# Hybrid diffusion layer on eight cores: modulation weights requested one tile later, neighbour queries moved to the second tile, weight conversions spaced on four semaphores

**Profile.** How to read it: one execution, slowest core, us unless ns; L and a number is a source line. 1 busy time by engine, 2 the same in 40 slices (tenths; PEclk the granted TensorE clock), 3 DMA queues, 4 the chain that set the end, 5 groups by cost and what they waited for, 6 DMA issues and landing times.

```text
span 2948.5 us, 67558 instructions; the slowest of 8 cores (2939.6 to 2948.5 us)
## 1 busy us (share of the span) xinstructions
PE 2674.3 (91%) x23618; PEld 1478.2 (50%) x23618; DVE 1405.2 (48%) x3444; ACT 1765.3 (60%) x2543; POOL 543.0 (18%) x1080
## 2 busy tenths in 40 slices
PE   1798999898989999999999989999999999998998
PEld 1443444444455556455656545555545565653443
DVE  1553534645655532465542355543236554235654
ACT  2332434435388888368987548887845898753222
POOL 2332421314401001030000130000103111002121
PEclk9899999999999999999999999999999999999999
DMA  9999999899977323643333661332373334245463
GB/s 188 207 201 190 207 203 235 171 233 186 241 157 155 127 91 120 222 141 111 100 125 104 190 214 64 109 119 83 115 234 130 109 102 137 95 144 172 150 214 107
DMA packets 181970, 457.40 MB, mean 155 GB/s; under 512 B 18268, under 2 KB 103036, under 8 KB 159112
## 3 DMA queue, kind: packets, MB, share of 16 engines
q1 hardware_dynamic: 118168, 403.28, 44.3%
q0 software_dynamic: 63472, 49.81, 13.8%
HBM read 434.53 MB, written 88.77 MB: 177 GB/s over the span
## 4 chain that ended last, share of the span: by engine, by line
PE 68%; DVE 7%; issue 7%; ACT 5%; SPq 5%; DMA 4%; POOL 3%; another core or an unknown queue 1%; DVEq 0%; ACTq 0%; POOLq 0%
PE B L751 16%; PE B L823 11%; PE S L735 9%; PE B L406 7%; PE S L406 7%; PE B L898 5%; PE S L412 4%; PE B L412 4%; ACT pTf L1116 3%; PE S L823 2%; SPq L2277 2%; DMA h2f<-w_ada 2%; PE B L880 1%; POOL st L1994 1%; PE S L880 1%
## 5 line engine op out<-in xcount | busy, mean ns | idle before, releaser
L1116 ACT ACTIVATE pTf<-S 128x1024 bf16<-128x1024 f32 x1184 | 1146.6, 1023 | 185.9 <-PE S L735 183.1
L751 PE MATMUL B<-KV,pTf 128*128 128x129 bf16 x9216 | 630.4, 221 | 0.9 <-DVE ovt L1670 0.5
L751 PEld LDWEIGHTS B<-KV,pTf 128*128 128x128 bf16 x9216 | 530.6, 98 | 123.9 <-issue 123.9
L823 PE MATMUL B<-h2f,ring 128*128 128x512 bf16 x1752 | 440.6, 382 | 20.1 <-DVE z L1839 18.3
L735 PE MATMUL S<-qT,KV 64*128 64x256 bf16 x4608 | 380.4, 274 | 51.6 <-ACT pTf L1116 39.0
L1992 POOL TENSOR_SCALAR st<-st 128x1 f32<-128x1 f32 (+1 forms) x349 | 88.6, 254 | 1403.9 <-DVE ovt L1595 1101.1
L735 PEld LDWEIGHTS S<-qT,KV 64*128 64x128 bf16 x4608 | 163.1, 94 | 327.2 <-issue 301.7
L823 PEld LDWEIGHTS B<-h2f,ring 128*128 128x128 bf16 x1752 | 157.8, 98 | 152.5 <-issue 23.3
L1994 POOL TENSOR_TENSOR st<-st,mhalf 128x1 f32<-128x1 f32 (+1 forms) x349 | 220.2, 631 | 53.3 <-POOL st L1992 2.8
L406 PE MATMUL B<-hT,ring 128*128 128x512 bf16 x912 | 215.1, 388 | 2.2 <-DVE ovt L1670 2.2
L406 PE MATMUL S<-hT,ring 128*128 128x512 bf16 x816 | 185.4, 383 | 8.7 <-ACT hT L1019 6.8
(11 more groups left out here) (269 smaller groups left out, 3225.1 us busy)
## 6 DMA issues: line engine op xcount, KB each, us to landing
ring<-Wscr SPq DMA_DIRECT2D x170, 1024.0 KB, 6.1
KV<-Vscr SPq DMA_DIRECT2D x96, 390.0 KB, 4.3
KV<-Kscr SPq DMA_DIRECT2D x96, 384.0 KB, 3.4
xb<-xs SPq DMA_DIRECT2D x64, 512.0 KB, 9.8
X1scr<-xb SPq DMA_DIRECT2D x24, 512.0 KB, 10.3
xb<-X1scr SPq DMA_DIRECT2D x24, 512.0 KB, 7.1
Wscr<-w_up POOLq DMA_DIRECT2D x22, 512.0 KB, 24.3
Vscr<-KV SPq DMA_DIRECT2D x9, 1040.0 KB, 25.6
```

What stands on the lines that cost most here:

```text
L751: j = e.matmul(out=PB[4 + s][:, mm * 129:(mm + 1) * 129], lhsT=pT[(a0 + i) % 4][:, mm, kt * Tq + s * 128:kt * Tq + s * 128 + 128], rhs=V, ...
L823: i = e.matmul(out=out, lhsT=wv[:, kc, col * 128:(col + 1) * 128], rhs=src[:, kc], start=(kc == 0), stop=(kc == 7))
L1116: e.activation(out=pT[x % 4][:, :, 0:2 * Tq], in_=S[x % 2][:, :].rearrange("p (m c) -> p m c", m=2)[:, :, 0:2 * Tq], func=AF.Exp, scale=0. ...
```

**Starting point.**

| | us |
|---|---|
| measured, median of 3 | 3035.47 |
| measured, lowest and highest | 2962.05, 3262.09 |
| profiled execution, own time | 2950.04 |
| profiled execution, span of the slowest core | 2948.5 |
| span of the fastest core | 2939.6 |
| TensorE busy (matmul) | 2674.3 (91%) |
| ScalarE, VectorE, GpSimd busy | 1765.3, 1405.2, 543.0 |

**Reference program.**

```python
def token_mixers(h, ctx_k, ctx_v, rope, p, lam_init):
    proj = h @ p["w_in"]
    u, va, q, k, v, ga, gb = jnp.split(proj, IN_SPLITS, axis=-1)
    a = chunk_gmlp(jax.nn.gelu(u), rmsnorm(jax.nn.gelu(va), p["g_sgu"]), p["w_s"], p["b_s"])
    ...
    if rope is not None:
        q = apply_rope(q, cos, sin)
        k = apply_rope(k, cos, sin)
    if ctx_k is not None:                 # latent tokens also read the cached context keys
        k = jnp.concatenate([ctx_k.reshape(B, S, N_HEADS_B, 2, HEAD_DIM_B), k], axis=1)
        v_all = jnp.concatenate([ctx_v, v], axis=1)
    ...
    o = diff_attention(q, k, v_all, lam)  # two 64-wide softmax maps a head, 128-wide values
    b = (rmsnorm(o, p["g_subln"]) * (1.0 - lam_init)).reshape(B, T, D_B)
    merged = jax.nn.sigmoid(ga) * (a @ p["w_a"]) + jax.nn.sigmoid(gb) * (b @ p["w_b"])
    return merged @ p["w_o"], k_own, v

def trunk_layer(x, cond, ctx_k, ctx_v, rope, p, lam_init):
    mod = jax.nn.silu(cond) @ p["w_ada"] + p["b_ada"]
    sh1, sc1, g1, sh2, sc2, g2 = jnp.split(mod[:, None, :], 6, axis=-1)
    h = rmsnorm(x, p["g_pre_mix"]) * (1 + sc1) + sh1
    mix, k_own, v_own = token_mixers(h, ctx_k, ctx_v, rope, p, lam_init)
    x = x + g1 * rmsnorm(mix, p["g_post_mix"])
    h = rmsnorm(x, p["g_pre_ffn"]) * (1 + sc2) + sh2
    x = x + g2 * rmsnorm(conv_ffn(h, p), p["g_post_ffn"])   # gated MLP with a width-3 convolution
    return x, k_own, v_own
```

**Modification.**

- `ada` groups 6 to 11 are requested in tiles 1 to 6. Before, 6 and 7 were requested before tile 0, and 8 to 11 in tiles 1 to 4. TensorE uses group 4 in tile 1 (before: tile 0), and so on, and group 11 behind tile 7.
- `nqueries` runs at the start of tile 1, on the copy `hTn` of the first tile's tokens, not at the end of tile 0. Its rotation on VectorE moves too.
- Conversions: none in tiles 0 and 1, then one a tile, so 6 in place of 8; every third step of P0's attention, every sixth of P1's, and every tenth of S0's, where ten of them fall (five before). None is left in the merges. At S0's start 19 are issued, 24 before.
- The conversions take four semaphores in turn. Each one waits on GpSimd until the one four places ahead has landed, and a ring load waits for its own conversion, not for a whole group.

```diff
--- before.py
+++ after.py
@@ -244,6 +244,7 @@
         t["steps"] = [(h, a, k) for h in range(NH) for a in range(t["nsub"]) for k in range(t["nst"])]
         t["F0"] = sum(NH * u["nsub"] * u["Tq"] // 128 for u in mix[:m])
         t["fill"] = None
+        t["pace"] = 3 if m == 0 else 6 if m == 1 else 10
     P0, P1, S0, S1, S2, S3 = mix
     LAST = S3["m"]
     ft = [P0, P1, S0, S1, S2, S3]
@@ -322,12 +323,15 @@
     for g in range(2):
         conv_order += [("wa", g), ("wb", g)]
     conv_order += [("wo", 0), ("wo", 1)] + [("upp", i) for i in range(11)] + [("dn", q) for q in range(6)]
-    conv_sem = {k: "conv%d" % (0 if i < 2 else 1 if i < 6 else 2 if i < 9 else 3 if i < 12 else 4 + (i - 12) // 5) for i, k in enumerate(conv_order)}
+    conv_sem = {k: "conv%d" % (i % 4) for i, k in enumerate(conv_order)}
     conv_end = {"cvk": 96}
+    conv_at = {}
     for k in conv_order:
         conv_end[conv_sem[k]] = conv_end.get(conv_sem[k], 0) + 16 * len(glist[groups[k][0]][1])
+        conv_at[k] = conv_end[conv_sem[k]]
     for g in range(2, 8):
         conv_sem["in", g] = "cvk"
+        conv_at["in", g] = 96
 
     def h2_free(t):
         if t["f"] >= 2:
@@ -444,7 +448,6 @@
                 proj(wv, blk, pb[:, 0:Tn], h).then_inc(sem["p_u"], 1)
             wdone(i, "p_u", w.at("u"))
             if t is P1:
-                w.wait_ge("nq", 4)
                 beside(wv, i, hTn[:, :, 0:128:127], 8, bank, "npx", NS1 + 2)
             ticks["in", 0, m] = w.at("tick")
             if late and not t["fill"]:
@@ -517,19 +520,20 @@
 
         def nqueries():
 
-            pb = bank("nq", "nq", 1)
+            pb = bank("nq", "nq", 3)
             w.wait_ge("nqw", 32)
+            w.wait_ge("nq", 1)
             for g in range(2):
                 for b in range(4):
                     o = (4 * g + b) * 2
                     for kc in range(8):
-                        i = e.matmul(out=pb[:, o:o + 2], lhsT=wq[g][:, kc, b * 128:(b + 1) * 128], rhs=hTs[0][:, kc, 0:128:127], start=(kc == 0), stop=(kc == 7))
+                        i = e.matmul(out=pb[:, o:o + 2], lhsT=wq[g][:, kc, b * 128:(b + 1) * 128], rhs=hTn[:, kc, 0:128:127], start=(kc == 0), stop=(kc == 7))
             i.then_inc(sem["p_nq"], 1)
 
         def nscores(j):
 
             pb = bank(("ns", j), "npx", j + 1)
-            w.wait_ge("nq", 3)
+            w.wait_ge("nq", 4)
             if j < NS1:
                 w.wait_ge("abd", 8 * (j + 1))
             else:
@@ -938,6 +942,8 @@
             normed()
             ticks["s1", j] = w.at("tick")
             src = hTs[j % 2]
+            if j == 1:
+                nqueries()
             for g in range(2):
                 w.wait_ge("s1w%d" % g, 16)
                 for jj in range(2):
@@ -954,9 +960,8 @@
                     tok(ring[2 + g][:, :].rearrange("p (k n) -> p k n", n=512), s, pb, src).then_inc(sem["p_vt"], 1)
             if j:
                 nvalues(j - 1)
-            else:
-                nqueries()
-            ada(4 + j)
+                ada(3 + j)
+        ada(11)
         rel[7] = ("modf", 4)
         rot[:] = [6, 7, 4, 5, 0, 1, 2, 3]
         for m, t in enumerate(mix):
@@ -1550,13 +1555,13 @@
                 e.tensor_scalar(out=ta[:, 0, c, :], in0=qv[:, 1, c, :], scalar1=rS[0][:, col], scalar2=None, op0=ALU.mult)
                 i = e.tensor_scalar(out=ta[:, 1, c, :], in0=qv[:, 0, c, :], scalar1=rS[0][:, col], scalar2=None, op0=ALU.mult)
             i.then_inc(sem["nq"], 1)
-            w.wait_ge("nq", 1)
+            w.wait_ge("nq", 2)
             for c in range(2):
                 col = slice(127 * c, 127 * c + 1)
                 e.scalar_tensor_tensor(out=ta[:, 0, c, :], in0=qv[:, 0, c, :], scalar=rC[0][:, col], in1=ta[:, 0, c, :], op0=ALU.mult, op1=ALU.subtract)
                 i = e.scalar_tensor_tensor(out=ta[:, 1, c, :], in0=qv[:, 1, c, :], scalar=rC[0][:, col], in1=ta[:, 1, c, :], op0=ALU.mult, op1=ALU.add)
             i.then_inc(sem["nq"], 1)
-            w.wait_ge("nq", 2)
+            w.wait_ge("nq", 3)
             w.wait_ge("pm", 4)
             for r in range(4):
                 p = slice(32 * r, 32 * r + 32)
@@ -1953,6 +1958,8 @@
             for g in range(2):
                 for s in (2 * g, 2 * g + 1):
                     normed(nx[s])
+                if j == 1 and g == 0:
+                    nrotated()
                 rope(T)
                 rope(T)
                 for s in (2 * g, 2 * g + 1):
@@ -1960,10 +1967,9 @@
             if j:
                 nadd(j - 1)
             else:
-                nrotated()
                 e.tensor_copy(out=hTn, in_=hTs[0][:, :, 0:128]).then_inc(sem["nq"], 1)
-            if 4 + j in (4, 5, 10, 11):
-                gates(4 + j)
+            for g in {1: (4,), 2: (5,), 7: (10, 11)}.get(j, ()):
+                gates(g)
         w.wait_ge("p_ada", 12)
         mods(16, 48)
         w.wait_ge("modf", 4)
@@ -2025,6 +2031,9 @@
 
         def convert(key):
             gi, nkc, ncols = groups[key]
+            last = conv_at[key] - 16 * len(glist[gi][1])
+            if last:
+                w.wait_ge(conv_sem[key], last)
             for src, off in glist[gi][1]:
                 e.dma_start(out=Wscr[gi, :, 0:nkc * ncols].rearrange("p (k n) -> p k n", n=ncols)[:, :, off:off + src.shape[1]],
                             in_=src.rearrange("(k p) n -> p k n", p=128)).then_inc(sem[conv_sem[key]], 16)
@@ -2061,7 +2070,8 @@
                 e.tensor_copy(out=h2[t["hi"]][:, :, T:T + 1], in_=nbR[:, :, :]).then_inc(sem["halo"], 1)
 
         def projections(t, late):
-            spread()
+            if t["kind"] == "p":
+                spread()
             if t["kind"] == "s":
                 w.wait_ge("p_wb", 8 * t["m"])
                 for _ in range(4):
@@ -2095,8 +2106,8 @@
                         if F >= 4:
                             w.wait_ge("bo", F - 3)
                         root(st[:, c + 3:c + 4], st[:, c + 4:c + 5], 128, EPS, "frs")
-                    if x // nst % 4 == 0 or t["kind"] == "s":
-                        spread()
+                if x % t["pace"] == t["pace"] // 5:
+                    spread()
                 if f:
                     while done < due(t, i):
                         next(f)
@@ -2182,7 +2192,7 @@
             e.dma_start(out=wq[g], in_=glist[groups["in", 2 + g][0]][1][0][0].rearrange("(k p) n -> p k n", p=128)).then_inc(sem["nqw"], 16)
         e.memset(ap=bo[2][:, 0:64], constant=0.0).then_inc(sem["pm"], 1)
         norms(range(NT))
-        for g in range(4, 8):
+        for g in range(4, 6):
             ada(g)
         for j in range(NS1):
             norms(range(NT))
@@ -2190,16 +2200,17 @@
                 w.wait_ge("p_nq", 1)
                 w.wait_ge("cvk", 32)
                 e.memset(ap=vloc[0][:, :, :, 128:130], constant=1.0).then_inc(sem["pm"], 1)
-            if 1 <= j < 5:
-                ada(7 + j)
+            if 1 <= j < 7:
+                ada(5 + j)
             w.wait_ge("kst%d" % (j % 2), 128 * (j // 2))
             if j >= 2:
                 w.wait_ge("p_ns", j - 1)
             for p in range(4):
                 rope(T, j % 2)
-                if p == 1:
+                if p == 1 and j >= 2:
                     spread()
         w.wait_ge("p_ada", 11)
+        w.wait_ge("p_gate", 6)
         e.dma_start(out=ckb, in_=ck.rearrange("(s p) n -> p s n", p=128)).then_inc(sem["ckl"], 16)
         w.wait_ge("vst1", 16 * (NS1 // 2))
         w.wait_ge("p_nv", 3 * (NS1 - 1))
@@ -2228,7 +2239,7 @@
                     return
                 key = wkeys[i]
                 gi, nkc, ncols = groups[key]
-                w.wait_ge(conv_sem[key], conv_end[conv_sem[key]])
+                w.wait_ge(conv_sem[key], conv_at[key])
                 if i >= NRING:
                     w.wait_ge(*wlast[i - NRING])
                 else:
```

**Effect.** New time over old: 0.9891, so faster.

| | before | after |
|---|---|---|
| median | 2994.85 us (6 runs) | 2932.72 us (6 runs) |
| lowest | 2960.41 us | 2926.44 us |
| profiled execution, mean span of the eight cores | 2945.1 us | 2919.1 us |

The ratio of after to before is 0.9891, 95% interval [0.9876, 0.9906]. The two medians differ by more than that; both kernels now and then run some per cent longer, and the ratio leaves such runs out. The kernel became 1.1% faster, about 32 us.

A forecast was written before the change was run, and what follows sets the result against it. The prediction took the DMA engines as the limit in the eight key and value tiles. Its terms, 14.7 + 10 + 3 - 5, about 23 us, laid on the lowest measured 2962.05 us, gave about 2940 us, between 2905 and 3015.

The forecast's parts named there:

- Sign and stretch: Whole kernel: faster by about 23 us, 0.8%, the change acting mainly in the first 400 us, the eight key and value tiles.
- Both waits at the end of tile 0 go, 14.7 us.: End of tile 0: TensorE's waits for query weights (5.5 us) and modulation group 4 (9.2 us) go entirely, 14.7 us.
- The wait for tokens shrinks by 10 us.: Eight tiles, after tile 0: TensorE's 23.5 us of waits for normalised tokens, whose loads come late, shrink by 10 us.
- two conversions fewer, 16 us of engine time: Eight tiles: two conversions fewer relieve the DMA engines by about 16 us.
- 3 us for the clock.: Eight tiles, where the granted clock falls to 0.87 during token waits: 3 us gained.
- 5 us lost as GpSimd's conversions stall in P0's attention.: P0's attention: six conversions about 10 us apart may stall GpSimd and delay the output projection's weights; 5 us charged.
- The way to a slower kernel that the prediction named: Both context tiles: late conversions hold GpSimd, delaying normalisations and rotations; 30 to 70 us stall, near 3015 us; slower by over 2%: 0.06.

**Why the prediction was right, and where a step missed.**

**The main cause.** The kernel became 1.1% faster (ratio 0.9891, about 32 us), and the gain lies in the first 400 us, in the eight tiles that make the keys and values. In the first of them the DMA engines are full in both kernels (share 1.12 between 80 and 120 us), and two things there held TensorE: modulation weights that it waited for a tile too soon, and float32-to-bf16 conversions queued beside the start-up weights, which slowed the token loads. With only the use of the modulation weights put back a tile earlier the eight key and value tiles took 314.8 us, 300.9 in the changed kernel. With only the six conversions of these tiles moved into tiles 0 to 5 they took 313.5 us. Before the change they took 328.3 us. These 27.4 us are the gain, beside 3.2 us in the context part, as the two profiled executions show it (means of the eight cores).

**The forecast time.** The prediction said 2940 us, 23 us or 0.8% faster; the median was 2932.72 us, 1.1% faster. Sign and stretch were right. For the eight tiles the prediction had 14.7 us of two waits, 10 us of token waits and 3 us of clock, 27.7 in all, and 27.4 came out. That is in part luck: 14.7 us was read on core 1 and held 5.5 us that hardly moved, while the wait that did go is 9.2 us there but 12.3 us on the mean of the cores. The total fell short since the 5 us charged against the change were not lost.

**"Both waits at the end of tile 0 go, 14.7 us."** The two waits are for modulation group 4 and for the weights of the neighbouring tokens' queries. Right for the modulation weights, wrong for the query weights. The first wait, 9.2 us on core 1 and 12.3 us on the mean of eight, is 0 after. The second, 5.5 us on core 1 and 6.3 us on the mean, is still 4.7 us on the mean. I reasoned that the weights "get a tile more", but from the end of tile 0 to the start of tile 1 there is no TensorE work in between once the modulation work has left: the query matmuls run at 108.3 us on core 1, 108.4 before. With the queries moved back to tile 0 and all else as changed, the eight tiles took 298.5 us, 300.9 in the changed kernel: that move brings nothing.

**"The wait for tokens shrinks by 10 us."** Right in mechanism and nearly in size: 17.3 us on the mean before, 5.9 after, so 11.4 us. The source was partly misplaced. I counted bytes: two conversions fewer, 16 us of engine time. With the same six conversions in tiles 0 to 5 instead of 2 to 7, 12.6 us of the tiles' gain went again, and the median token load in 70 to 300 us landed in 21.9 us and not 15.1 on core 1 (20.6 and 17.1 on the mean). So the place matters; what the two fewer conversions bring by themselves was not isolated. The kernel with all conversions as before and the rest as changed took 320.3 us there, which leaves some 7 us for it and for its coarser semaphores together. Requesting two modulation groups (4 MB) early again lengthened the tiles by 4.6 us, with a ratio of 0.9904 [0.9874, 0.9935] that doesn't part it from the changed kernel.

**"3 us for the clock."** Right, though no row had been given for its size. TensorE's busy time in the eight tiles is 289.3 us before and 286.4 after with the same matmuls, and the mean granted clock of that stretch rises from 0.94 to 0.97. In the window of 240 to 280 us of core 1 it was 0.87 in the kernel before, which waited 23.5 us for tokens between 200 and 400 us, and 0.91 in the changed one, which waited 9.1. Nearly all the time the clock is at one of two levels, 1.2 and 2.4 GHz; such a number is a share of both. The matmuls of 128x512 follow each other every 216 ns at the upper level and every 427 ns at the lower. With each piece of busy time multiplied by the granted share of full speed, the busy time is 279.0 us before and 279.3 after, so the 2.9 us are the clock's.

**"5 us lost as GpSimd's conversions stall in P0's attention."** This term missed: the context tiles with S0's projections took 3.2 us less. What failed is the landing time. I took 54.8 us, measured in the crowded first tiles, for conversions that go out about 10 us apart and each wait for the one four ahead. On core 1 six did go out so, at 464 to 514 us, but the first four landed in 20.7 to 38.8 us, less than four gaps, and behind them requests became rarer (the next two at 567 and 599 us). None of GpSimd's waits between 375 and 780 us is for a conversion. The chain of waits of the changed kernel does run through such a late conversion (core 1, 375 to 780 us; start, us, what):

```profile
493.62 38.83 DMA Wscr<-w_o
532.57 12.73 DMA ring<-Wscr
545.64 5.34 PE S L416 x24
```

but TensorE had work nearly up to then. Its waits between 375 and 780 us hold only this for it:

```profile
PE S L416 <- DMA ring<-Wscr: 2.1, 1, 2.1
```

On the other cores it is 0 to 2.7 us.

The way to a slower kernel that the prediction named, GpSimd held by conversions through both context tiles, did not happen. Kernels with the new spacing of the conversions took 406.0 to 409.3 us for this stretch, those with the old one 411.9 and 411.8. Whether the fewer conversions there or their spacing gives these 3 to 6 us was not tried.

The waits and the clock add up: the time that TensorE is idle in the eight tiles falls from 39.0 to 14.5 us, which is 24.5, and its busy time by 2.9 us: the 27.4 us.

The Trainium skill, page "DMA: Bandwidth & Descriptors", section "Issuing engines are not separate DMA queues", states that transfers started by SyncE and by GpSimd run on the same 16 DMA engines and interleave. This case's traces agree: the token loads are SyncE's and the conversions GpSimd's, and with the conversions' part of the change alone the median token load fell from 25.4 to 17.9 us (core 1).

**What to carry to other kernels.**

Where the DMA engines are full, bulk work that no one needs yet costs by where it stands, even on another engine's queue: keep it out of the stretch in which the start-up weights land (six conversions two tiles too early cost 12.6 us here), and check this by the landing time of the transfers that are needed. A wait of an in-order engine for early-requested data is removed by placing the use later, behind work that is ready; moving a use across a point with no work in between moves the wait along. A late transfer in the chain of waits is judged by the consumer's own wait (2.1 us here), not by its length in the chain (38.8 us).

**What was not expected of the hardware.**

SyncE's issuing of DMAs was itself on the chain of waits before, and holds much less of it after the change. The chain's shares by engine on the page of before (core 1):

```profile
PE 68%; DVE 7%; issue 7%; ACT 5%; SPq 5%; DMA 4%; POOL 3%; another core or an unknown queue 1%; DVEq 0%; ACTq 0%; POOLq 0%
```

and on that of after (core 5):

```profile
PE 77%; DVE 6%; issue 5%; DMA 4%; ACT 4%; POOL 2%; another core or an unknown queue 1%; SPq 0%; DVEq 0%; ACTq 0%; POOLq 0%
```

The pages show different cores, which exaggerates it: over the eight cores SyncE's issues hold 81 to 134 us of the chain before (mean 108) and 13 to 74 us after (mean 39).

Single issues of token loads by SyncE took 327 to 3747 ns before (median 762) and 327 to 2555 ns after (median 428), on core 1. The conversions on GpSimd's queue are what lengthens them: the mean of the eight cores' medians is 760 ns before, 400 with the conversions' part of the change alone, 778 with the modulation and query part alone, 518 with the whole change, and 761 with its six conversions in tiles 0 to 5. That the DMA engines are full does not suffice for it, as between 80 and 120 us they are as full after the change as before (share 1.12). By what way a conversion makes an issue long was not isolated.
